# Chunk stage of an RWKV-7 mixer: the triangular inverse by doubling starts from the identity, with six levels in place of a seed and five

**Trace summary.** One profiled execution on the slowest core, in us unless ns is written; L12 is line 12 of the kernel. 1 busy time (PEld: TensorE's weight loads), 2 busy tenths in 40 slices (PEclk: granted clock), 3 DMA queues, 4 the chain that ended last, 5 costly groups with the idle time before them and its releaser, 6 DMA issues. The chain is left out here.

```text
span 3529.0 us, 65027 instructions
## 1 busy us (share of the span) xinstructions
PE 3175.5 (90%) x26297; PEld 2058.8 (58%) x26298; DVE 1396.8 (40%) x2396; ACT 991.4 (28%) x1780; POOL 152.3 (4%) x210
## 2 busy tenths in 40 slices
PE   4998888874999999999999979977899899877998
PEld 3888778764333333333333358764688688655786
DVE  5545655566111111111111167345533364546333
ACT  2343332421111111111111123344422223435221
POOL 0000000013000000000000200000000000000000
PEclk8999989986999999999999889987999999979999
DMA  6730232054999999989989733130132232310331
GB/s 228 243 124 20 88 103 90 15 190 180 398 374 409 410 363 364 409 313 408 408 314 409 303 99 96 43 62 25 49 96 96 70 85 84 50 37 1 108 96 59
DMA packets 273090, 645.84 MB, mean 183 GB/s; under 512 B 36890, under 2 KB 97050, under 8 KB 270978
## 3 DMA queue, kind: packets, MB, share of 16 engines
q1 hardware_dynamic: 255746, 605.14, 47.5%
q0 software_dynamic: 6224, 21.24, 1.6%
q10 hardware_dynamic: 10928, 16.79, 1.4%
HBM read 599.83 MB, written 43.27 MB: 182 GB/s over the span
## 5 line engine op out<-in xcount | busy, mean ns | idle before, releaser
L1764 PE MATMUL ps<-raw,ex_xT 128*64 128x512 f32 x3072 | 678.9, 594 | 4.0 <-DMA raw<-in_w_dram 4.0
L1764 PEld LDWEIGHTS ps<-raw,ex_xT 128*64 128x64 f32 x3072 | 218.7, 137 | 419.1 <-issue 408.9
L1863 DVE TENSOR_SCALAR ex_gl<-ps 128x256 f32<-128x256 f32 x96 | 40.8, 425 | 949.0 <-PE ps L1764 949.0
L1764 PE MATMUL ps<-raw,ex_aT 128*64 128x512 f32 x1536 | 349.1, 596 | 3.1 <-DMA raw<-in_w_dram 3.0
L1764 PEld LDWEIGHTS ps<-raw,ex_aT 128*64 128x64 f32 x1536 | 105.5, 137 | 214.6 <-issue 206.4
L2023 PE MATMUL ps<-zlo,hh 128*128 128x512 f32 (+1 forms) x448 | 169.8, 379 | 0.0
L2024 PE MATMUL ps<-zhi,hl 128*128 128x512 f32 (+1 forms) x448 | 169.0, 377 | 0.0
L2022 PE MATMUL ps<-zhi,hh 128*128 128x512 f32 (+1 forms) x448 | 168.7, 376 | 0.4 <-DVE hl L2152 0.4
L2569 PE MATMUL ps<-uu_hi,hh 128*128 128x512 f32 x384 | 151.5, 395 | 10.6 <-DVE uu_lo L2681 10.6
L2571 PE MATMUL ps<-uu_hi,hl 128*128 128x512 f32 x384 | 152.8, 398 | 0.0
L2570 PE MATMUL ps<-uu_lo,hh 128*128 128x512 f32 x384 | 152.5, 397 | 0.0
(11 more groups left out here) (583 smaller groups left out, 5945.3 us busy)
## 6 DMA issues: line engine op xcount, KB each, us to landing
raw<-in_w_dram SPq DMA_DIRECT2D x384, 1024.0 KB, 18.7
oT<-in_w_in_dram SPq DMA_DIRECT2D x64, 512.0 KB, 3.6
u_raw<-in_w_in_dram SPq DMA_DIRECT2D x24, 1024.0 KB, 5.2
expert_out<-xn SPq DMA_DIRECT2D x4, 4096.0 KB, 16.8
expert_out<-ex_yrow ACTq DMA_DIRECT2D x98, 128.0 KB, 5.7
late_ada<-in_w_ada_dram SPq DMA_DIRECT2D x12, 1024.0 KB
early_w<-in_w_in_dram SPq DMA_DIRECT2D x10, 1024.0 KB, 6.6
kv_memT<-memory_turned SPq DMA_DIRECT2D x8, 1024.0 KB, 5.9
```

The lines of the kernel that those rows point to most:

```text
L1764: mm = pe.matmul(o, x, M["raw"][:, (slot + LATE_SLOTS) % RING, k, h * 512:(h + 1) * 512], start=(s >= 8 and kk == 0), stop=(kk == 7))
```

**Old kernel.**

- measured time, median of 3 runs: 3538.24 us (3537.39 to 3541.27)
- the profiled execution's own time: 3530.76 us
- its span in the profile: 3529.0 us
- mean granted TensorE clock over the span: 0.943
- TensorE matmul busy: 3175.5 us (90%)
- VectorE busy: 1396.8 us (40%)
- ScalarE busy: 991.4 us (28%)
- GpSimd busy: 152.3 us (4%)
- first chunk stage, 284.50 to 334.00: busy of TensorE matmul: 46.26 us of 49.50
- same stretch, VectorE and ScalarE busy: 25.69 and 13.99 us
- same stretch, granted TensorE clock: 1.00 in each part

**Reference program.**

```python
def step(s, inp):
    r_t, w_t, k_t, v_t, aa_t, bb_t = inp
    sa = jnp.einsum('dbhij,dbhj->dbhi', s, aa_t)
    s = s * w_t[..., None, :] + sa[..., :, None] * bb_t[..., None, :] + v_t[..., :, None] * k_t[..., None, :]
    y_t = jnp.einsum('dbhij,dbhj->dbhi', s, r_t)
    return s, y_t

state, ys = lax.scan(step, state0, xs)
```

**Change tried.** The list of levels gains b = 1 in front. `nearest`, `turn_seed`, `seed_kept` and `begin` go, with the semaphores eyes, near and seed. GpSimd writes the identity into xt as well as into x, and its two copies release the first level directly.

```diff
--- before.py
+++ after.py
@@ -753,7 +753,7 @@
 def rwkv_chunks(nc, ps, T, W):
 
     S = T["s"]
-    levels = (2, 4, 8, 16, 32)
+    levels = (1, 2, 4, 8, 16, 32)
     nq, nl = TA // 2, len(levels)
     LAT = TT // 2
     Y_BANK, T_BANK = (0, 4, 6), (1, 5, 7)
@@ -783,9 +783,9 @@
         return bc(S(name).rearrange("p (d s) -> p d s", d=2), 2, 4).bitcast(U32)
 
     each = [f"{n}{g}" for n in ("y_prod", "y_out", "x_prod", "x_out", "t_prod", "t_out") for g in range(nq)]
-    with stage(nc, "eyes", "scores", "masked", "near", "seed", "y_begun", "x_begun", "akv", "akv_out",
+    with stage(nc, "scores", "masked", "y_begun", "x_begun", "akv", "akv_out",
                "wu_prod", "wu_out", "q_prod", "q_out", "g_prod", "g_out", "o_prod", "o_out", *each) as (
-            block, eyes, scores, masked, near, seed, y_begun, x_begun, akv, akv_out,
+            block, scores, masked, y_begun, x_begun, akv, akv_out,
             wu_prod, wu_out, q_prod, q_out, g_prod, g_out, o_prod, o_out, *by_group):
         y_prod, y_out, x_prod, x_out, t_prod, t_out = (by_group[i * nq:(i + 1) * nq] for i in range(6))
 
@@ -793,7 +793,8 @@
         def _(pool):
             eye = bc(S("eye2"), 1, 8)
             for g in range(nq):
-                pool.tensor_copy(x[g].rearrange("p (u s) -> p u s", u=8), eye).then_inc(eyes, 1)
+                pool.tensor_copy(x[g].rearrange("p (u s) -> p u s", u=8), eye).then_inc(x_out[g], 1)
+                pool.tensor_copy(xt[g].rearrange("p (u s) -> p u s", u=8), eye).then_inc(t_out[g], 1)
 
         @block.tensor
         def _(pe):
@@ -829,27 +830,8 @@
                                                decayed(hs, d, tt, c2), start=True, stop=True)
                 mm.then_inc(scores, 1)
 
-            def nearest(g):
-                for d in range(2):
-                    for t2 in range(2):
-                        tt = 2 * g + t2
-                        for h, c2 in quads(True):
-                            hs, cs = halves[h], halves[c2]
-                            at = (2 * d + t2) * CH
-                            mm = pe.matmul(ps[cs, (Y_BANK, T_BANK)[h][g], at:at + CH], decayed(hs, d, tt, c2),
-                                           W["bt"][hs, d, tokens(tt, c2)], start=True, stop=True)
-                mm.then_inc(near, 1)
-
             def col(u):
                 return slice(u * CH, u * CH + CH)
-
-            def turn_seed(g):
-                pe.wait_ge(x_out[g], 1)
-                for u in range(8):
-                    for c2 in range(2):
-                        here, far = halves[c2], halves[1 - c2]
-                        mm = pe.matmul(ps[far, T_BANK[g], col(u)], x[g][here, col(u)], S("eye2")[here, :], start=True, stop=True)
-                mm.then_inc(seed, 1)
 
             def product_y(l, g):
                 pe.wait_ge(x_out[g], l + 1)
@@ -940,20 +922,11 @@
 
             score(0)
             score(1)
-            pe.wait_ge(masked, 1)
-            nearest(0)
             pe.wait_ge(masked, 2)
             score_context(2)
-            pe.wait_ge(masked, 3)
-            nearest(1)
-            pe.wait_ge(masked, 4)
-            nearest(2)
             product_akv(0)
             product_akv(1)
-            turn_seed(0)
-            turn_seed(1)
             product_akv(2)
-            turn_seed(2)
             with pe.Fori(0, nl) as l:
                 product_y(l, 0)
                 product_y(l, 1)
@@ -978,20 +951,13 @@
                 act.wait_ge(y_prod[g], l + 1)
                 act.activation(y[g], ps[:, Y_BANK[g], :], ACT.Copy).then_inc(y_out[g], 1)
 
-            def seed_kept(g):
-                act.wait_ge(seed, g + 1)
-                act.activation(xt[g], ps[:, T_BANK[g], :], ACT.Copy).then_inc(t_out[g], 1)
-
             def akv_kept(g):
                 act.wait_ge(akv, g + 1)
                 act.activation(W["arow"][:, :, 4 * g:4 * g + 4, 1, :], ps[:, AKV_BANK[g], :].rearrange("p (d i s) -> p d i s", d=2, i=4), ACT.Copy).then_inc(akv_out, 1)
 
             akv_kept(0)
             akv_kept(1)
-            seed_kept(0)
-            seed_kept(1)
             akv_kept(2)
-            seed_kept(2)
             for l in range(nl):
                 for g in range(nq):
                     y_kept(l, g)
@@ -1023,15 +989,6 @@
                         to = m[g].rearrange("p (d h t) (k a s) -> p h d (t k) a s", d=2, h=2, k=2, a=2)[:, h, :, :, 0, :]
                         dve.tensor_tensor(to, by_dir(ps[:, SCORE_BANK[g] + h, :]), strict, ALU.mult).then_inc(masked, 1)
 
-            def begin(g):
-                dve.wait_ge(eyes, g + 1)
-                dve.wait_ge(near, g + 1)
-                pick = bc(S("near1").rearrange("p (d s) -> p d s", d=2), 2, 2).bitcast(U32)
-                for h in range(2):
-                    last = dve.copy_predicated(by_dir(x[g])[:, :, 2 * h:2 * h + 2, :], pick,
-                                               ps[:, (Y_BANK, T_BANK)[h][g], 0:256].rearrange("p (d t s) -> p d t s", d=2, t=2))
-                last.then_inc(x_out[g], 1)
-
             def advance(l, g):
                 b = levels[l]
                 if l < nl - 1:
@@ -1060,9 +1017,6 @@
             mask(0)
             mask(1)
             mask(2)
-            begin(0)
-            begin(1)
-            begin(2)
             for l in range(nl):
                 for g in range(nq):
                     advance(l, g)
```

**Outcome.** The edit hardly moved the run time (+0.35%).

The changed kernel took 3546.71 us in the median of 8 runs (3540.63 to 3551.46), the kernel before 3537.81 us (3529.66 to 3542.25). The ratio is 1.0035, with a 95% interval of 1.0025 to 1.0045: about 12.4 us more. In a later set of runs on one chip it was 1.0032 (1.0020 to 1.0043), 3542.70 us against 3530.80 us. The spans of the two profiled executions differ by 9.9 us.

A forecast was written before the change was run, and what follows sets the result against it. TensorE was taken to set the pace in the chunk stage, run four times. Per stage 6.1 us added less 2.8 us saved gives 3.3 us, four times 13.2 us: 3538.2 + 13.2 = 3551.4 us, range 3545 to 3557.

The forecast's parts named there:

- A steady pass of 6.1 us is added: In the chunk stage's loop over levels: one more turn adds a steady 6.1 us per stage, whatever the level.
- The 96 turns by which TensorE transposed the seed: Between the last mask and the loop: removing these TensorE matmuls shortens the lead-in by about 2.8 us per stage.
- The first pass keeps its old length: At the loop's start: the first pass stays first, at 7.85 us, so the added turn costs a steady 6.1 us.
- its other side: Strongest way to no slowdown: first pass 1.75 us shorter, another 0.3 us gone ahead, leaving 1.25 us per stage, 3543 us.
- The 96 nearest products lie under VectorE's masks: Ahead of the loop: these line 839 matmuls lie mostly under the masks, so removing them brings some 0.2 us.
- The forecast's reading of the first stage: TensorE's idle 0.80 us ahead of the last nearest products ends where the masks hold the next products anyway.
- GpSimd's second copy of the identity costs nothing: Ahead of the loop: two sets of GpSimd copies, some 3.4 us, end before the masks do.

**Why the prediction was right.**

The forecast was 3551 us, plus 13.2 us, with a range of 3545 to 3557; measured were 3546.7 us and plus 12.4 us (ratio 1.0035, 1.0025 to 1.0045). The main cause is the one that was named: the change trades work ahead of the loop over levels for one more turn of a loop in which TensorE sets the pace, and the turn is the dearer one. The extra level costs 24.4 us over the four chunk stages: the passes behind the first take 97.76 us against 73.32 us, and with the level added and nothing removed the stages took 25.2 us more than before. The removal gives back 15.2 to 15.8 us of it: that is how much longer the stages are with seeds and level together than in the changed kernel.

Below, "lead-in" is the time from the first mask of a stage to ScalarE's first eviction of y, and "first pass" the time from there to the same eviction one level later. The steps of the forecast:

- A steady pass of 6.1 us is added, whatever the level: right. Passes of 6.1 us were seen in every kernel, and the level b = 1 costs what the others do.
- The 96 turns by which TensorE transposed the seed are worth 2.8 us a stage in the lead-in, 11.2 us in all: right. With the turns alone put back, the lead-ins at full clock took 12.66 us against 9.92 us, 2.7 us a stage.
- The first pass keeps its old length: wrong. The four first passes were together 3.7 and 2.8 us shorter in the two traces of the changed kernel. Less code ahead of them shortens them: TensorE's stalls in them end 1.2 to 1.6 us after a 16 KB packet of the instruction queue lands. The forecast had this only on its other side, as unexplained idle time that might go, at up to 8.2 us (2.05 us a stage).
- The 96 nearest products lie under VectorE's masks, and taking them out brings 0.2 us a stage: right only beside the turns. With the turns in place, the kernel that has the nearest products too has stages only 1.0 us longer in all (272.58 against 271.61 us). Without the turns, the same products cost 8.9 to 9.5 us. The forecast's reading of the first stage was also short: TensorE's idle 0.80 us ahead of the last of them ended at 292.04, 0.33 us behind the masks. The busy time of these products was hidden under the masks, but their instructions were not: 96 products that nothing reads gave stages of 266.2 us written out and 259.4 us as a loop of three turns over 32 of them, against 256.8 and 257.3 us with none. Some 2 to 3 us of the difference between the two forms are a lower clock in the one.
- The forecast's sum has no term for TensorE's clock, which the kernel before held at full speed in its four lead-ins and first passes. With the nearest products gone, TensorE waits for the masks for up to 2.30 us, and in two of the four stages the granted clock fell to 0.50 during or behind this wait. Those lead-ins took 11.27 and 11.41 us, the other two 9.92 and 9.93 us: 2.8 us are lost again. That the wait brings this on is likely but not shown: in all traces the clock fell in 4 of the 12 lead-ins with this wait and in none of the 20 without. In all, the lead-ins got 10.3 us shorter; at full clock it would have been about 13.2 us (estimate from these lead-ins).
- GpSimd's second copy of the identity costs nothing: it ended at 289.07 us, the masks at 291.39 us.

By the stages' sums the removal was thus priced 4 to 5 us too low (11.2 for 15.2 to 15.8 us), and that is after the lower clock took 2.8 us of it back. That the whole came out within 1 us is luck: the stages grew by 9.4 us and not 13.2, and the median difference of 12.4 us is itself some 3 us above that. This rest is within the interval (8.8 to 15.9 us), and where it lies is not shown.

What stays open is the rule by which costs of code do not add: turns alone put back cost 14.3 to 14.9 us, nearest products alone 8.9 to 9.5 us, both together 15.2 to 15.8 us. Every stall follows a packet, but at which instruction it falls, and why it differs between stages of one kernel, was not isolated. Nor is it known why the clock fell after some stalls and not after others of the same length.

**What to carry to other kernels.**

To price an extra pass of a hardware loop, take a steady pass and not the first: 6.1 us against 6.3 to 9.6 us here. Replacing a special case ahead of a loop by one more turn pays only if the special case costs more than a turn: here 3.8 to 4.0 us against 6.1 us a stage. Work that fits into an engine's wait can still cost later if it is written out as instructions, since the wait is also when the instructions catch up. Where the trace shows idle time that no engine ends, and a packet on the instruction queue landing just ahead of its end, many small matmuls of the same form are worth trying as a loop: here about 5 us in place of 8 to 10 us for 96 of them in four stages, from one trace of each form. And before idle time is called the cause of a longer pass, the granted clock of that stretch is to be read: two stages of one kernel differed by 1.5 us through it alone.

**What the hardware showed that was not expected.**

TensorE's code has a price of its own when matmuls are short. Ahead of the loop a pair of weight load and matmul took 29 ns (5.61 us for 192 in the kernel before), so that 128 pairs, one packet of 16.4 KB, last 3.7 us; in a steady pass it took 21 ns (6.1 us for 288). In the lead-ins and first passes TensorE stood idle for 3.5 to 12.9 us over four stages with no engine to wait for, and each of the 62 stalls of over 0.3 us ended 1.20 to 1.59 us after a packet of the instruction queue had landed.

Short idle times of TensorE can be followed by a lower clock. Eight times within the chunk stages of the eight traces the granted clock fell to 0.50, each time during an idle time of 1.4 to 2.3 us or 0.6 to 1.8 us behind its end; where this fell into the lead-in, it cost 1.4 to 1.6 us. More often such an idle time was not followed by it: with the turns put back TensorE waited 2.2 to 2.3 us for the masks in all four stages, and the clock fell in one.

The third thing lies far from the change. All five kernels in which something was put back or added were 4 to 7 us slower in one stretch behind the last chunk stage: from the end of that stage to the first expert matmul it is 164.9 us before, 164.3 and 164.5 us in the changed kernel, and 168.8 to 171.2 us in the five. In it the clock was at its lower level for 91 us before, 87 and 88 us in the changed kernel, and 97 to 107 us in the five. Two stretches of 20 us each, beginning 80 us behind the end of the last chunk stage; first the changed kernel (us, busy time and instructions of PE, PEld, DVE, ACT and POOL, granted clock, DMA share, GB/s):

```profile
810.08:830.08 20.00, 13.13 (x61) 10.70 (x59) 11.92 (x21) 5.71 (x9) 0.65 (x2) 0.84 0.24 57
830.08:850.08 20.00, 14.39 (x104) 13.55 (x104) 11.76 (x22) 8.01 (x9) 12.07 (x6) 0.76 1.02 399
```

and the kernel with the turns put back:

```profile
823.21:843.21 20.00, 13.04 (x58) 10.73 (x56) 12.00 (x21) 6.02 (x9) 0.62 (x2) 0.89 0.26 68
843.21:863.21 20.00, 19.41 (x88) 18.62 (x88) 7.19 (x7) 6.13 (x6) 12.16 (x6) 0.50 1.00 386
```

In the second stretch the granted clock was 0.76 in one and 0.50, the lower level of 1.2 GHz throughout, in the other, and in the other TensorE got through 88 matmuls in place of 104 while being busy for 19.41 in place of 14.39 us. What it did in the 20 us before was nearly the same in both (13.13 and 13.04 us busy, clock 0.84 and 0.89). Why the clock fell earlier in five kernels was not tried, and each has one trace. It is part of why medians of these kernels lie further from the kernel before than their stages do: with the turns put back the stages are 24.2 us longer, the median 34.2 us. A difference of 5 us between two kernels of this size can come from a clock step in a stage that neither of them changed.
